# Index scores of a sparse-attention layer: the pass with the keys' remainder on 64 rows for each head

### What does this kernel compute?

```python
# 16 index heads of 64 dims; prompt of 1024 tokens in query blocks of 128
iscore = einsum('bthd,bsd->btsh', qi, ki_all) * (IDX_DIM ** -0.5)
iscore = einsum('btsh,bth->bts', relu(iscore), wi) * (N_IDX_HEADS ** -0.5)
iscore = where(admissible, iscore, -inf)
_, sel = top_k(iscore, topk)          # 256 keys for a query
```

### Which lines change?

The matmuls with the keys' remainder take the rounded query alone: 64 rows instead of 128. The even head's rounded query is already in rows 0 to 63 of `qst`; the odd head's is copied by ScalarE into rows 64 to 127 of `pt_lo`, a buffer of the softmax steps (`q_odd`). The product of the two remainders is no longer computed. The order of the matmuls is new: first the passes with the rounded keys of both heads, then, piece by piece, the 64-row matmul of the even and of the odd head. The placement model is given three matmul times instead of four for a HEAD step, and 1.7 us instead of 1.1 for ScalarE's copy.

```diff
         if kind == "HEAD":
+            pe += 3 * (max(n, 256) / 2400 + 0.05)
             for _ in range(2):
-                pe += 2 * (max(n, 256) / 2400 + 0.05)
...
-            a, d = {"QI": (1.1, 1.3), "QQ": (0.65, 0.9), "IKS": (0.65, 1.5), "QS": (1.9, 2.7)}[kind]
+            a, d = {"QI": (1.7, 1.3), "QQ": (0.65, 0.9), "IKS": (0.65, 1.5), "QS": (1.9, 2.7)}[kind]
...
+        q_odd = pt_lo[ID:P].rearrange("p u t -> p (u t)").rearrange("p (h t) -> p h t", h=IH // 2)
...
+                    k, c = pieces(b)
                     for odd in range(2):
                         pe.wait_ge(sem_isum, max(2 * n - 1 + odd, 0))
-                        q = qst[:, 2 * hp + odd]
-                        score_product(b, 4 + 2 * odd, ((q, keys_hi), (q, keys_lo))).then_inc(sem_head_pe, 1)
+                        for x in range(k):
+                            nc.tensor.matmul(ps[:, 4 + 2 * odd + x, 0:c], qst[:, 2 * hp + odd], keys_hi[:, c * x:c * (x + 1)],
+                                             start=True, stop=False)
+                    for x in range(k):
+                        for odd in range(2):
+                            q = q_odd[:, hp] if odd else qst[0:ID, 2 * hp]
+                            last = nc.tensor.matmul(ps[:, 4 + 2 * odd + x, 0:c], q,
+                                                    keys_lo[ID * odd:ID * odd + ID, c * x:c * (x + 1)],
+                                                    start=False, stop=True)
+                            if x == k - 1:
+                                last.then_inc(sem_head_pe, 1)
...
-                    copy(qv[:, 1024 * step[2]:1024 * step[2] + 1024], qraw[:]).then_inc(sem_qi_hi, 1)
+                    half = step[2]
+                    copy(q_odd[:, 4 * half:4 * half + 4],
+                         qraw[ID:P].rearrange("p (h o t) -> p h o t", h=4, o=2)[:, :, 1])
+                    copy(qv[:, 1024 * half:1024 * half + 1024], qraw[:]).then_inc(sem_qi_hi, 1)
```

### What did one profiled run look like?

One profiled execution on the slowest core, in us unless ns is written; L12 is line 12 of the kernel. 1 busy time (PEld: TensorE's weight loads), 2 busy tenths in 40 slices (PEclk: granted clock), 3 DMA queues, 4 the chain that ended last, 5 costly groups with the idle time before them and its releaser, 6 DMA issues.

```text
span 2158.6 us, 29639 instructions
## 1 busy us (share of the span) xinstructions
PE 2108.5 (98%) x11309; PEld 1850.4 (86%) x11309; DVE 1558.9 (72%) x2343; ACT 851.0 (39%) x1217; POOL 459.0 (21%) x201
## 2 busy tenths in 40 slices
PE   6999999999999999999999999999999999999997
PEld 6999999999999988788887777788788787888886
DVE  8887778888888877988586677899996544252105
ACT  7543333333333454334454344542323444342222
POOL 0000000000000023333332333233344322343331
PEclk9999999999999999999999999999999999999999
DMA  6442332222322446445365353323324433367344
GB/s 254 156 154 103 124 111 85 85 95 88 110 85 85 168 152 139 155 139 148 101 171 168 119 171 102 114 89 108 106 98 141 147 110 113 109 207 269 134 159 160
DMA packets 169548, 287.76 MB, mean 133 GB/s; under 512 B 43584, under 2 KB 97856, under 8 KB 169280
## 3 DMA queue, kind: packets, MB, share of 16 engines
q1 hardware_dynamic: 169408, 285.86, 40.6%
HBM read 244.25 MB, written 41.56 MB: 132 GB/s over the span
## 4 chain that ended last, share of the span: by engine, by line
PE 84%; DVE 10%; issue 2%; ACT 1%; DMA 1%; SPq 0%; POOL 0%; DVEq 0%; ACTq 0%
PE ps L1291 31%; PE ps L1358 25%; PE ps L1392 18%; PE ps L1413 5%; PE ps L1462 2%; DVE isc L2229 2%; DVE top L2228 2%; PE ps L1264 2%; DVE w_lo L1909 1%; PE ps L1529 1%; DMA conv<-in_x_prompt 1%; ACT w_hi L1561 1%; DVE isc L2216 0%; PE ps L1509 0%; DVE F L2300 0%
## 5 line engine op out<-in xcount | busy, mean ns | idle before, releaser
L1243 POOL TENSOR_TENSOR w_lo<-w_raw,w_hi 128x1024 fp32r<-128x1024 f32 x186 | 456.4, 2454 | 1653.9 <-ACT w_hi L1561 1653.9
L1291 PE MATMUL ps<-xop,w_hi 128*128 128x320 f32 x3424 | 758.5, 311 | 25.8 <-DVE w_lo L1909 17.5
L1358 PE MATMUL ps<-act_parts,w_hi 128*128 128x512 f32 x1952 | 619.6, 398 | 2.9 <-POOL w_lo L1243 1.8
L1561 ACT ACTIVATE w_hi<-w_raw 128x1024 fp32r<-128x1024 f32 x346 | 366.0, 1058 | 598.0 <-PE ps L1392 193.5
L1291 PEld LDWEIGHTS ps<-xop,w_hi 128*128 128x128 f32 x3424 | 575.9, 189 | 28.1 <-DVE w_lo L1909 22.6
L1291 PE MATMUL ps<-xop,w_lo 128*128 128x320 f32 x1712 | 530.9, 310 | 0.0
L1358 PEld LDWEIGHTS ps<-act_parts,w_hi 128*128 128x128 f32 x1952 | 361.9, 188 | 86.7 <-issue 4.1
L1358 PE MATMUL ps<-act_parts,w_lo 128*128 128x512 f32 x976 | 386.2, 396 | 0.0
L1392 PE MATMUL ps<-w_hi,act_parts 128*128 128x512 f32 x1024 | 337.1, 397 | 2.1 <-ACT nat L1722 1.8
L1291 PEld LDWEIGHTS ps<-xop,w_lo 128*128 128x128 f32 x1712 | 323.6, 189 | 0.0
L1392 PEld LDWEIGHTS ps<-w_hi,act_parts 128*128 128x128 f32 x1024 | 192.7, 188 | 49.0 <-ACT nat L1722 2.2
(11 more groups left out here) (198 smaller groups left out, 1976.9 us busy)
## 6 DMA issues: line engine op xcount, KB each, us to landing
w_raw<-in_w_in SPq DMA_DIRECT2D x244, 512.0 KB, 4.5
w_raw<-in_w_out SPq DMA_DIRECT2D x72, 512.0 KB, 5.1
conv<-in_x_prompt SPq DMA_DIRECT2D x17, 512.0 KB, 5.9
conv<-z_mix SPq DMA_DIRECT2D x28, 256.0 KB, 3.8
qraw<-z_qi SPq DMA_DIRECT2D x24, 256.0 KB, 4.5
x<-in_x_a SPq DMA_DIRECT2D x8, 640.0 KB, 9.4
fin_x<-in_x_prompt SPq DMA_DIRECT2D x10, 512.0 KB, 8.1
out<-o_nat SPq DMA_DIRECT2D x10, 512.0 KB, 2.8
```

The source lines that it names most:

```text
L1243: nc.gpsimd.tensor_tensor(w_lo[:, r], weight_source(h), w_hi[:, r].bitcast(F32), ALU.subtract).then_inc(sem_w_lo, 1)
L1291: last = nc.tensor.matmul(ps[:, bank, 0:HALF_A], wt[:, o % RING, k], xop[:, u, part, k], start=(start and k == 0 and wt is w_hi and part = ...
L1358: last = nc.tensor.matmul(ps[:, bank, 0:T_B], wt[:, r, k % 8], a[:, k], start=(k == 0 and wt is w_hi and a is act_hi), stop=(k == KT - 1 a ...
L1561: return nc.scalar.activation(out, in_, ACT.Copy)
```

### What were the times without the change?

| | |
|---|---|
| time, median of 3 runs | 2161.11 us (2159.15 to 2161.64) |
| span of the profiled execution | 2158.6 us |
| PE busy | 2108.5 us (98%), 11309 matmuls |
| PE weight loads busy | 1850.4 us (86%) |
| DVE busy | 1558.9 us (72%) |
| ACT busy | 851.0 us (39%) |
| chain that ended last, by engine | PE 84%, DVE 10%, issue 2% |
| chain that ended last, line 1413 (score matmuls) | 5% |

### What did the forecast say?

TensorE was taken to bound the stretch where the change acts. From 2161 us, 10 us off for heads streaming together and 16 us on for shape changes gave 2167 us, range 2150 to 2179.

### What happened to the run time?

New time over old: 1.0107, so slower.

| | before | changed |
|---|---|---|
| time, median of 4 runs | 2160.77 us | 2185.86 us (2182.69 to 2186.69) |
| ratio of the runs | 1 | 1.0107, 95% interval 1.0092 to 1.0122 |
| span of the profiled execution | 2158.6 us | 2183.5 us |
| PE busy | 2108.5 us | 2113.4 us |
| span less PE busy | 50.1 us | 70.1 us |

The kernel became 25 us slower. It was measured again beside the experiments, on another chip: 2181.99 us against 2162.26 us, ratio 1.0098 (1.0084 to 1.0113). TensorE's busy time grew by 4.9 us; 20 of the 25 us are time in which its matmuls stand still.

The account below looks back on a forecast made before the run.

Parts of the forecast that it names:

- The direction: Whole kernel: slightly slower, 2167 us; chances slower 0.52, within 0.2% 0.20, faster by over 0.2% 0.28.
- the two terms that were worked out: Index steps on TensorE: 10 us gained by even and odd matmuls streaming together, 16 us lost to array shape changes.
- the side work is placed anew: Side work around the matmuls: its new placement was worth a few us either way, with nothing in the sum.
- The gain by streaming together: Remainder pass, 48 index steps: perfect overlap of the heads' matmuls saves 15.5 of 31 us; 10 us counted.
- the 0.11 us a step: Index step on TensorE: the odd matmul's weight load, behind the even one's, gives back about 0.11 us a step.
- The price of the shape changes: Index steps on TensorE: the array's shape changes twice a step; at 0.34 us, 48 steps lose 16 us.
- the reading that loads stop running ahead: Trace at 1118.96 us, where shape changes: the load due 0.23 us later comes at 1119.52, ordinary rhythm at 1120.91.
- TensorE bounds the stretch: Stretch of the index steps: TensorE busy in nearly every slice, so what a step takes goes almost straight into the end.
- The extra copy on ScalarE: ScalarE's longer copy for a query block, 12 times: lies off the path.
- with full overlap and no price for the shape: Index steps, strongest way to the other side: 64-row halves need no drain and pairs overlap fully; about 2149 us.
- the round trip read from the trace: TensorE's shape change and back, read around 1118.96 to 1120.91 us: costs 0.26 to 0.37 us.
- The 0.34 us in the sum: Index steps on TensorE: price taken for each step's shape change and back, 16 us over 48 steps.

### Why was the prediction wrong?

The change cost 25 us (1.07%, again 0.98% on another chip), where 6 us were forecast and 2179 us was the upper bound. The direction was right, and the two terms that were worked out came close; what failed is a term that was set aside in half a sentence.

**The main cause is the table of slots,** which says after which slot of projection matmuls each attention step is issued. The kernel before with nothing but the placement model's two lines changed was 0.85% slower (0.71 to 0.99%), 18 us; the changed matmuls with the old table cost 0.58%, 12.5 us; and the two don't add up. The new line books all matmul time of an index step ahead of the first relu, so the model holds steps for longer and spreads them: the last selection round of block 7 moves from slot 956 to 982, behind the slots 970 to 977 in which VectorE splits the output projection's operands. Its mask is ready only at 1707.3 us. ScalarE waited 18.65 us for the mask's way through HBM and the loads behind it, and a value product whose operand ScalarE still had to copy waited 15.2 us. TensorE's granted clock fell to its lower level in that idle time and was still there for the first 3.6 us of matmuls behind it. About 14 of the 25 us arise there by the traces and 11 before it, some 4 of those from a collision of VectorE and GpSimd that comes and goes (last section). The prediction said of the table: the side work is placed anew, worth a few us either way. That is the step that failed. The diff shows the two lines, and the table can be worked out from the source without a chip; it was not.

**Which line does what.** With the matmul time of the changed kernel booked half for each head, as before's line does, the one long wait gave way to four shorter ones of 7.7 us in all, and the kernel stood at 1.0061 instead of 1.0107 and 1.0098. In the kernel before, moving the same amount of time ahead of the first relu cost 0.40% and brought a wait of 9.6 us of the same kind; only lengthening the copy in the model cost 0.40% too, without that wait; its trace has smaller waits in several places and three more short stretches at the lower clock. So the late mask is one cause within the table and not all of it; what in the second shift costs is not settled.

**The gain by streaming together: 10 us forecast, 11.5 us measured** (both heads on the same half of the array's rows against the two halves: 1.0111 against 1.0058; the two profiles differ by 7.1 us). The trace has both weight loads and both matmuls of a pair start at the same time, so the 0.11 us a step that the prediction took off for the odd head's load does not show, and that the gain came close to 10 us is in part luck. The Trainium skill says in "TensorE: Matmul & The Clock Gate", "Part 3: Packing small matmuls — row/col tiling", that small matmuls can run concurrently in the array, each in its own row group; the trace agrees, with equal starts.

**The price of the shape changes: 16 us forecast, 17 us measured** (34.8 us for 96 round trips with two in each step, 0.36 us each, so 17.4 us for 48). That carries the price from a kernel with two round trips a step to one with a single one, so 17 us is an estimate. The prediction had read the price from a change to 64 columns of weights and back, and the reading that loads stop running ahead held for 64 rows too: 0.37 us of standing still on the way in and again on the way out in block 7. The Trainium skill says in "TensorEngine Tiling (Array Packing)", Key Properties, that changing the tiling mode drains TensorE; the trace agrees, with those 0.37 us.

**A cost that the prediction didn't see: the even head's scores come late.** To pair the heads, the remainder pass of both comes last, so the even head's relu can't run beside the odd head's matmuls any more. The new order alone, on 128 rows and with the same matmuls, cost 0.37%; giving the even head's signal late in the old order cost 0.31%. Relu and two sums then take about 3.8 us from the end of the even head's passes until the odd head's banks are free, and the steps of the last block come 5.2 us apart, where 12 projection matmuls (2.80 us) and a step (1.86 us) took 4.66 before. With the new table this cost was absent (order and table together 0.82%, the table alone 0.85%), which fits its steps standing further apart. So it explains why the changed matmuls cost 0.58% with the old table, and most likely why the halves don't add up; it is not a part of the 25 us as the change was made.

**That TensorE bounds the stretch,** so that what an index step takes from it goes almost straight into the end, was only half right. Leaving the whole remainder pass out of the kernel before took 31 us of streams away and 11.9 us off the time. With that table, a change to the remainder pass could hardly have gained more, even at no cost. For losses it held better: a step of block 7 takes 0.4 us more than its six streams, which makes 38 us for 96 round trips, and 34.8 us of such a loss reached the end.

The sum for the change as made: 18 us for the table (with the order's cost in it), 17 us for the shapes, less 11.5 us for the pairing, 24 us; measured 21 to 25 us. It is an estimate from terms measured in different kernels: measured side by side, the changed kernel was only 0.16% (3.5 us) above the order with the new table, where 17 less 11.5 would be 5.5 us, and the intervals overlap. The extra copy on ScalarE is nothing (0.9994), as forecast.

Two figures of the prediction don't follow from their own terms: with full overlap and no price for the shape the time would be 2161 - 15.5 = 2145.5 us, not 2149; and the round trip read from the trace comes to 0.29 to 0.38 us, not 0.26 to 0.37. The 0.34 us in the sum lies in both.

### What carries over to other kernels?

When a change also touches the model that places work, work out the new placement and look at what moves behind a fixed deadline before pricing a single instruction; run the old instructions with the new table as the first experiment. Two half-height matmuls that stream together only pay when many of them follow one change of shape: here a round trip of 0.36 us met savings of one or two streams (matmuls) of 0.15 to 0.23 us. And when two results are produced together instead of one after the other, count the consumers' chain from the later start.

### What did the runs show that was not expected?

- On 128 and on 64 rows a weight load of float32r takes the same 0.18 to 0.19 us; that it has half the rows saves nothing.
- VectorE and GpSimd held each other up, in one of two ways, in one and the same kernel. From about 792 us on, beside subtractions of GpSimd for the weights, six subtractions on VectorE took 3.69 us in some profiles (first the kernel before) and 8.1 us in others (then the new order alone):

```profile
792.39 3.69 DVE L1909 TENSOR_TENSOR act_parts<-conv,act_parts 128x512 fp32r<-128x512 f32 x6
```

```profile
791.96 8.10 DVE L1917 TENSOR_TENSOR act_parts<-conv,act_parts 128x512 fp32r<-128x512 f32 x6
```

  In the first case GpSimd's three subtractions took 11.08 us in all instead of about 2.7 us each. Where VectorE lost, the first index step waited about 5 us (4.2 to 5.6). It was so in 7 of 17 profiles, in the changed kernel's first and not in its second, so the change doesn't decide it alone. All four profiles of one chip had it and none of the three of another, so what decides it is open. The Trainium skill says in "SBUF — State Buffer", "SBUF: two separate sides", that VectorE, with two inputs in SBUF, and GpSimd share a pair of ports by an exclusive lock, held for the whole instruction by whoever starts first; the two outcomes agree with that, though no run here took the collision away.
